# First input slabs three abreast, two gate groups inside forget slabs, and one mean-squares step moved

**Trace summary.** How to read it: one execution, slowest core, us unless ns; L and a number is a source line. 1 busy time by engine, 2 the same in 40 slices (tenths; PEclk the granted TensorE clock), 3 DMA queues, 4 the chain that set the end, 5 groups by cost and what they waited for, 6 DMA issues and landing times.

```text
span 417.8 us, 4680 instructions; the slowest of 8 cores (414.1 to 417.8 us)
## 1 busy us (share of the span) xinstructions
PE 404.3 (97%) x1918; PEld 335.8 (80%) x1918; DVE 234.8 (56%) x245; ACT 251.2 (60%) x234; POOL 56.3 (13%) x99
## 2 busy tenths in 40 slices
PE   7999999999999999999999989979999999999994
PEld 6887878888888888888888868868888888889783
DVE  2797986496696239366154142541515729488842
ACT  4694679656994486891558718374576307347611
POOL 0003680020020101003401112012000100000000
PEclk9999999999999999999999999989999999999998
DMA  7964919669359567517969995858935328636301
GB/s 207 347 206 155 188 44 236 134 115 292 65 101 207 140 144 193 116 38 147 224 133 274 205 290 124 215 104 224 246 82 151 52 50 256 229 121 195 108 0 50
DMA packets 11109, 66.94 MB, mean 160 GB/s; under 512 B 1616, under 2 KB 1616, under 8 KB 4944
## 3 DMA queue, kind: packets, MB, share of 16 engines
q0 software_dynamic: 7488, 50.33, 50.9%
q1 hardware_dynamic: 3456, 16.30, 12.1%
q10 hardware_dynamic: 144, 0.00, 0.0%
HBM read 66.11 MB, written 0.52 MB: 159 GB/s over the span
## 4 chain that ended last, share of the span: by engine, by line
PE 68%; DMA 14%; ACT 7%; DVE 6%; issue 3%; SPq 1%; DVEq 0%; POOL 0%; ACTq 0%
PE prod L1338 23%; PE prod L1350 21%; PE mix L1399 9%; PE mix L1350 6%; DMA hi<-pairs 5%; PE prod L1526 4%; DMA XC<-xT 3%; DMA lo<-pairs 3%; DMA WO<-w_out 2%; DVE H L1054 2%; DVE XC L914 2%; ACT lo L566 2%; PE mix L1437 1%; ACT WOh L818 1%; PE mix L1408 1%
## 5 line engine op out<-in xcount | busy, mean ns | idle before, releaser
L1338 PE MATMUL prod<-xh,hi 128*128 128x512 f32 x208 | 81.3, 391 | 0.0
L1338 PE MATMUL prod<-xh,lo 128*128 128x512 f32 x208 | 81.0, 389 | 0.0
L1338 PE MATMUL prod<-xl,hi 128*128 128x512 f32 x208 | 80.9, 389 | 0.0
L566 ACT ACTIVATE lo<-hi 128x2048 fp32r<-128x2048 f32 x22 | 41.8, 1909 | 43.3 <-DMA hi<-pairs 43.3
L1350 PE MATMUL prod<-hi,xh 128*128 128x512 f32 x128 | 50.5, 394 | 0.0
L1350 PE MATMUL prod<-lo,xh 128*128 128x512 f32 x128 | 49.9, 390 | 0.0
L1350 PE MATMUL prod<-hi,xl 128*128 128x512 f32 x128 | 49.8, 389 | 0.0
L1338 PEld LDWEIGHTS prod<-xh,lo 128*128 128x128 f32 x208 | 39.0, 188 | 8.2
L1338 PEld LDWEIGHTS prod<-xl,hi 128*128 128x128 f32 x208 | 39.1, 188 | 8.0
L1338 PEld LDWEIGHTS prod<-xh,hi 128*128 128x128 f32 x208 | 39.0, 188 | 7.9
L423 POOL DMA_DIRECT2D lo<-pairs x22 | 19.0, 881 | 128.6 <-ACT lo L566 128.6
(11 more groups left out here) (234 smaller groups left out, 740.8 us busy)
## 6 DMA issues: line engine op xcount, KB each, us to landing
hi<-pairs POOLq DMA_DIRECT2D x22, 1024.0 KB, 7.9
lo<-pairs POOLq DMA_DIRECT2D x22, 1024.0 KB, 9.3
WO<-w_out SPq DMA_DIRECT2D x4, 2048.0 KB, 9.9
gwh<-gates POOLq DMA_DIRECT2D x4, 512.0 KB, 7.8
gwl<-gates POOLq DMA_DIRECT2D x4, 512.0 KB, 5.3
raw<-pairs SPq DMA_DIRECT2D x3, 512.0 KB, 14.7
XC<-xT SPq DMA_DIRECT2D x3, 512.0 KB, 13.2
I<-xT SPq DMA_DIRECT2D x2, 512.0 KB, 9.4
```

The source lines that it names most:

```text
L566: A(lo[i][:], hi[i][:], ACT.Copy, scale=-1.0).then_inc(minus_high, 1)
L1338: ins = M(product(g)[:, half * HALF:(half + 1) * HALF], w[:, i % 2, k], u[:, half, k], start=(first and k == 0), stop=(last and k == KD - 1))
```

**Old kernel.**

| what | before |
|---|---|
| time, median of 3 | 419.05 us |
| the profiled execution's own time | 419.54 us |
| its span, core 2 (the slowest) | 417.8 us |
| spans of cores 0 to 7 | 414.1, 416.7, 417.8, 415.0, 417.3, 414.2, 414.7, 417.4 us |
| mean granted TensorE clock, cores 0 to 7 | 0.998, 0.990, 0.992, 0.995, 0.993, 0.992, 0.997, 0.993 |
| TensorE busy | 404.3 us (97%) |
| ScalarE busy | 251.2 us (60%) |
| VectorE busy | 234.8 us (56%) |

**Task.**

```python
u = rmsnorm(h, pre_norm_w)
lru_x, lru_gate, q, f_raw, v, hgrn_gate = split(u @ w_in)       # w_in: 1024 x 6144
xc = causal_depthwise_conv(lru_x, conv_w, conv_b)               # 4 taps
y_lru = rg_lru(xc, w_a, b_a, w_x, b_x, lam) * silu(lru_gate)    # gates: 4 blocks of 256 x 256
f = lb + (1 - lb) * sigmoid(f_raw)
o = hgrn2_chunked(silu(q), 1 - f, v, log(f))                    # 8 heads of 128
y_hgrn = rmsnorm(o, gnorm_w) * silu(hgrn_gate)
out = h + rmsnorm(concat(y_lru, y_hgrn) @ w_out, post_norm_w)
```

**Patch.** Slabs X0, X1 and X2 are multiplied side by side as x lands. Their weights lie together in memory, k by k, in six pieces; X3's follow as one load. The first two blocks of x are loaded in halves. ScalarE squares block k-2 behind block k, and the row sums stand after the seventh of eight k steps. Gate groups 3 and 4 move between the two halves of slabs F3 and F5, and the negations of several weights and the loads of F3 and V2 change places. The second mean squares come after row block 4.

```diff
-PIECES = [slice(0, 2), slice(2, 4), slice(4, 8)]
+PIECES = [slice(0, 1), slice(1, 2), slice(2, 3), slice(3, 4), slice(4, 6), slice(6, 8)]
+BESIDE = 3
+CUT_X = 2
...
 # a slab waits for the job two before it; X3 for the first x_scaled
-            return {"X": x_scaled, "V": values_ready, "F": f_scaled}[name], j + 1
+            return {"X": x_scaled, "V": values_ready, "F": f_scaled}[name], (1 if g == 3 else j + 1)
...
 # GpSimd: loads of later weights
                 high("q", 8)
                 high("q", 9)
+                high("F", 3)
                 low("q", 8)
                 low("q", 9)
-                high("F", 3)
                 low("F", 3)
                 high("V", 3)
                 high("q", 10)
+                high("V", 2)
                 low("V", 3)
                 low("q", 10)
-                high("V", 2)
                 low("V", 2)
...
 # ScalarE: start
                 high_piece(0)
                 act.wait_ge(pnw_landed, 16)
-                x_part(0)
-                x_part(1)
-                high_piece(1)
-                x_part(2)
-                x_part(3)
-                high_piece(2)
-                for k in range(4, KD):
+                for k in range(KD):
                     x_part(k)
-                square(0)
-                square(1)
-                high_half(0)
-                for k in range(2, KD):
-                    square(k)
-                high_half(1)
+                    for i, piece in enumerate(PIECES):
+                        if piece.start == k + 1:
+                            high_piece(i)
+                    if k > 1:
+                        square(k - 2)
+                square(KD - 2)
+                square(KD - 1)
+                high_fourth()
...
-                minus_part("G", 0)
                 act.wait_ge(square_sums_done, 1)
...
+                minus_part("G", 0)
                 first_tap(0)
                 first_tap(1)
...
-                minus_part("q", 1)
...
+                    if b == 0:
+                        minus_part("q", 1)
+                    elif b == NB - 2:
-                    if b == NB - 2:
                         minus_part("q", 3)
...
 # ScalarE: forget stage
+                    if h == 3:
+                        minus_part("q", 8)
+                    elif h == 5:
+                        minus_part("V", 3)
                     hist_decay(h)
                     if h == 1:
                         minus_part("q", 6)
                         minus_part("q", 7)
                         minus_part("F", 2)
-                    elif h == 2:
-                        minus_part("q", 8)
+                    elif h == 3:
                         minus_part("q", 9)
-                    elif h == 3:
                         minus_part("F", 3)
-                    elif h == 4:
-                        minus_part("V", 3)
+                    elif h == 5:
                         minus_part("q", 10)
-                    elif h == 5:
                         minus_part("V", 2)
...
 # VectorE: scaling of the first slabs
+                def first_scaled():
+                    dve.wait_ge(prod_done, 1)
+                    dve.wait_ge(squares_added, KD - 1)
+                    dve.wait_ge(rstd_ready, 1)
+                    TT(XS[:, 0:HALF], prod[0][:, 0:HALF], rstd_b[:, 0:HALF], ALU.mult)
+                    dve.wait_ge(rstd_ready, 2)
+                    scaled(1)
+                    TT(XS[:, HALF:], prod[0][:, HALF:], rstd_b[:, HALF:], ALU.mult).then_inc(x_scaled, 1)
...
 # TensorE: first products
+                    for k in range(KD - 1):
+                        piece_at(k, piece_high)
+                        for n, halves in enumerate([(0,), (1,)] if k < CUT_X else [(0, 1)]):
+                            pe.wait_ge(x_high, x_parts(k, n))
+                            for part in range(2):
+                                if part:
+                                    piece_at(k, piece_low)
+                                for j in range(BESIDE):
+                                    for half in halves:
+                                        first_product(j, k, half, first(j)[part], xh)
+                            pe.wait_ge(x_low, x_parts(k, n))
+                            for j in range(BESIDE):
+                                for half in halves:
+                                    first_product(j, k, half, first(j)[0], xl)
+                        if k == KD - 2:
+                            square_sums()
+
+                    pe.wait_ge(x_low, x_parts(KD - 1, 0))
+                    for j in range(BESIDE):
+                        wh, wl = first(j)
+                        for half in range(2):
+                            first_product(j, KD - 1, half, wh, xh)
+                            first_product(j, KD - 1, half, wl, xh)
+                            ins = first_product(j, KD - 1, half, wh, xl, last=True)
+                        ins.then_inc(prod_done, 1)
...
-                            if g == 2 and half == 0 and k == KD - 2:
-                                square_sums()
+                        if between and half == 0:
+                            between()
...
-                        slab("X", 2 * b + 2)
+                        if b:
+                            slab("X", 2 * b + 2)
                         slab("X", 2 * b + 3)
...
-                gate_group(3)
-                slab("F", 3)
+                slab("F", 3, lambda: gate_group(3))
...
-                gate_group(4)
-                slab("F", 5)
+                slab("F", 5, lambda: gate_group(4))
...
-                mean_squares(1)
                 pe.wait_ge(wout_low, 4)
                 for m in range(4, KD):
                     for cs in OUT_PARTS:
                         out_products(m, cs)
+                    if m == 4:
+                        mean_squares(1)
```

More of the change, by code:

```diff
@@ L117, in build @@
             with ExitStack() as first:
-                raw = sb("raw", [P, 2 * D], c=first)
-                raw1 = sb("raw1", [P, 2 * D], c=first)
+                raw = sb("raw", [P, 4 * D], c=first)
             hi, lo = [None] * SLOTS, [None] * SLOTS
@@ L222, in build @@
         x_landed = [sem(f"x_landed{k}") for k in range(KD)]
-        x_late_landed = sem("x_late_landed")
-        half_landed = [sem(f"half_landed{i}") for i in range(2)]
+        x_late_landed = [sem(f"x_late_landed{k}") for k in range(CUT_X)]
+        fourth_landed = sem("fourth_landed")
         piece_landed = [sem(f"piece_landed{i}") for i in range(len(PIECES))]
@@ L239, in build @@
         piece_high, piece_low = sems("piece_high piece_low")
-        half_high, half_low = sems("half_high half_low")
+        fourth_high, fourth_low = sems("fourth_high fourth_low")
         minus_high, prod_done = sems("minus_high prod_done")
@@ L282, in piece_view, with fourth_view, x_parts @@
             k = PIECES[i]
-            return t_[:, 2 * P * k.start:2 * P * k.stop].rearrange("p (s k c) -> p s k c", s=2, c=P)
+            return t_[:, BESIDE * P * k.start:BESIDE * P * k.stop].rearrange("p (s k c) -> p s k c", s=BESIDE, c=P)
+        def fourth_view(t_):
+            return t_[:, BESIDE * D:].rearrange("p (k c) -> p k c", c=P)
+        def x_parts(k, h):
+            return 2 * k + h + 1 if k < CUT_X else k + CUT_X + 1
         def xs(i):
@@ L333, in _, with block @@
             def _(sp):
-                def block(table, cs):
-                    flat = table.rearrange("p c -> (p c)")
+                def block(flat, cs):
                     return flat[P * cs.start:P * cs.stop].rearrange("(p c) -> p c", p=P)
+                first_weights = pairs[0:2].rearrange("n p c -> (n p c)")
                 def load_piece(i):
                     k = PIECES[i]
-                    cs = slice(2 * P * k.start, 2 * P * k.stop)
-                    sp.dma_start(raw[:, cs], block(pairs[0], cs)).then_inc(piece_landed[i], 16)
@@ L344, in load_half, with load_fourth @@
-                def load_half(s):
-                    cs = slice(s * D, (s + 1) * D)
-                    sp.dma_start(raw1[:, cs], pairs[1][:, cs]).then_inc(half_landed[s], 16)
-                def load_x(k):
-                    sp.dma_start(stage[k][:], xT[k]).then_inc(x_landed[k], 16)
+                    cs = slice(BESIDE * P * k.start, BESIDE * P * k.stop)
+                    sp.dma_start(raw[:, cs], block(first_weights, cs)).then_inc(piece_landed[i], 16)
+                def load_fourth():
+                    cs = slice(BESIDE * D, 4 * D)
+                    sp.dma_start(raw[:, cs], block(first_weights, cs)).then_inc(fourth_landed, 16)
@@ L351, in _ @@
+                def load_x(k):
+                    if k >= CUT_X:
+                        sp.dma_start(stage[k][:], xT[k]).then_inc(x_landed[k], 16)
+                        return
+                    for h in range(2):
+                        cs = slice(h * HALF, (h + 1) * HALF)
```

(112 more changed lines are left out.)

**Forecast.** TensorE was taken as the bound, busy 404.3 of 417.8 us. Core 4, next slowest at 414.3 us, gave 3.5 us, clock perhaps 1 us more: 419.05 - 4.5 = 414.5 us, range 412.5 to 416.6 us.

**Effect.** The edit saved 1.3% of the run time.

| what | before | after |
|---|---|---|
| time, median of the runs beside each other | 418.97 us | 413.59 us |
| ratio, 95% interval | | 0.9868 (0.9849 to 0.9886) |
| the profiled execution's own time | 419.54 us | 412.88 us |
| spans of cores 0 to 7 | 414.1 to 417.8 us | 410.1, 409.7, 409.8, 410.7, 411.1, 409.5, 410.4, 411.2 us |
| mean granted clock | 0.990 to 0.998 | 0.996 to 0.999 |

The ratio takes off 1.32%, 5.5 us. One execution of the changed kernel, at 432.21 us, had two cores at a mean granted clock of 0.93; the median above counts it and the ratio leaves it out. The spread over the cores shrank from 3.7 to 1.7 us.

The account below looks back on a forecast made before the run.

Parts of the forecast that it names:

- two such places: Forget stage: TensorE waits 2.7 us before the second gate transpose for ScalarE's keys, 2.1 us before gate groups for low parts.
- the two waits and the clock: Forget stage on the profiled core: 2.7 us key wait, 2.1 us low-part wait, 1.9 us slower matmuls; 6.7 us gained.
- The second pair of terms: Second gate transpose: 2.7 us wait for keys removed, plus 1.9 us from matmuls back at full pace.
- The start: First three slabs: about 1 us of the 1.3 us x wait removed, but VectorE's convolution chain caps the gain at 0 to 1 us.
- the account of core 4: Core 4 becomes slowest: 417.3 us minus 2.5 us group wait minus 0.5 us at the start gives 414.3 us.
- Its group wait: Core 4, forget stage: 2.5 us of waiting for the gate group's low part goes away.
- waiting for the squares of the output: Core 4: TensorE keeps its 2.1 us wait for the squares of the output.
- the 1 us for the clock: Whole kernel: clock given back adds perhaps 1 us to the gain.
- the sum: Kernel time: 419.05 us minus 4.5 us gives 414.5 us.
- The move of the mean squares: Second mean squares, placed after row block 4: changes no wait, 0 us.
- The way to a slower time: First three slabs end late, conv chain starts 2 us later, q8, q9, F3 low parts late: 420.5 us; chance slower 0.03.
- the rival: The slower outcome: late start and packed low parts reaching the second group late, 420.5 us; chance slower 0.03.

**Why the prediction came out 0.9 us high.**

The main cause of the gain of 5.5 us is the forget stage: gate groups 3 and 4 stand half a slab later, ScalarE's negations and two loads come in a new order, and TensorE no longer waits there. With that part alone the kernel took 414.83 us beside 419.15 us, ratio to the executions beside it 0.9883 (0.9855 to 0.9911), 4.9 us; with the start alone it took 417.88 us, ratio 0.9969 (0.9952 to 0.9986), 1.3 us. The forecast of 414.5 us met a measured 413.59 us.

- That TensorE can only win where it waits or loses clock, and that the forget stage holds two such places, was right. On all eight cores of the changed kernel neither gate group waits any more, and no key or gate transpose does: the stretch with group 3 takes 18.7 us everywhere (before 21.3 to 23.3 us), the one with group 4 19.6 us (before 19.6 to 24.1 us).
- For the then slowest core, core 2, the forecast was 6.7 us from the two waits and the clock: 2.1 us for the low parts, and 2.7 + 1.9 us at the second gate transpose. Its stretch with group 3 gave 2.65 us (21.34 to 18.69) and the one with group 4 gave 4.55 us (24.11 to 19.56), together 7.2 us. The second pair of terms was met to 0.1 us; the first left out 0.5 us that the stretch lost beyond its two waits even at a granted clock of 1.00.
- That placing and order work together was taken for granted, and here lies what the diff hides. With the groups moved alone the kernel was 2.1% slower: ScalarE stood at the negations of q8 and q9 until 259.4 us, and TensorE waited 5.1 us for the keys. With the order changed alone it was 1.4% slower: the adding DMAs of q8 and q9 went out late, and group 4 waited 3.8 us. With both, neither wait came: the half slab's delay is what pays for the later negations.
- The start was forecast at 0 to 1 us, capped by VectorE's convolution chain, and counted as 0.5 us for core 4. On the core that the forecast looked at this was right: its gates began at 52.97 instead of 53.07 us, with TensorE now waiting 0.9 us for VectorE. What was missed is that all cores come down to the same cap, those that had waited most for x too, core 1 from 55.27 to 52.56 us, core 4 from 53.33 to 52.24 us. By the kernel's time the start alone was worth 1.3 us.
- **The step that failed is the account of core 4**, which the forecast took for the next slowest, at 414.3 us. It ended at 411.1 us. Its group wait was put at 2.5 us, with perhaps 1 us of clock for all; the stretch gave 4.66 us: 2.5 us of wait had 2.1 us more behind it, with matmuls at a granted clock of 0.57, where cores that kept 1.00 lost only 0.5 us. It was to keep 2.1 us of waiting for the squares of the output, but waited 0.6 us: that wait is not one core's own, since with the start alone changed core 4 waited 0.5 us and core 6 1.3 us; what sets its length stays open. Against both, 1.2 us were given back in a wait nobody had forecast. The low parts of V3, q10 and V2 now go out together, at 292.9, 295.5 and 297.3 us, where V3's went at 286.6 us, and core 4 waits 1.3 us for one of them ahead of 312.25 us. With the forget stage alone changed up to 1.0 us of this wait came too, on four of eight cores.
- That the total came out within 0.9 us is in part luck. Core 4 was put 2.2 us too late even with the 1 us for the clock, but another core set the time: core 7 ended last, at 411.2 us, where the sum supposes a slowest span of 413.3 us. The two traced executions differ by 6.7 us, more than the 5.5 us of all of them.
- The move of the mean squares was forecast at 0 us. It was not run by itself; the two other parts' ratios, multiplied, leave nothing for it that could be measured.
- The way to a slower time, a late start and late low parts ahead of group 4, did not come: those parts went out at 261.7 and 264.4 us on core 2 and no half of the group waited. The run with the order alone, where they did arrive late, shows that the rival was real, and that the half slab kept it away.

**What to carry to other kernels.**

When a transfer's last step is triggered by one engine (here ScalarE's negation) and its use sits on another, place and order are one decision: give the consumer more time first, then spend that time on moving the trigger off the critical copies. A test of one alone misleads: here each alone was slower, by 2.1% and 1.4%. A change that takes a wait away from every core should be priced by the stretch on each core, at the clock it was granted, since the slowest core of the next run is another. And when three transfers are brought together to serve one wait, look for the user further down whose data was early before.

**What the runs showed of the hardware.**

The same wait of 1.8 us for group 3's second half stood on all eight cores of the kernel before. On cores 1, 3, 4 and 5 the granted clock fell to 0.57 to 0.62 over the next stretch from 244 to 248 us, on the other four it stayed at 1.00, though the wait was as long; beyond the waits themselves the stretch from key transpose 1 to 2 took 1.9 to 2.3 us more than after the change on the first four, and 0.5 us more on the others. Longer waits took the clock down each time: in the run with the groups moved alone and in the one with the negations and loads reordered alone TensorE waited 2.9 to 5.1 us by the second gate transpose and group 4, and on all sixteen cores the granted clock of the next 4 us was 0.50 to 0.65. In the kernel before the clock also did not fall at once: core 4 began again at 243.00 us at full pace, and from 244.57 us its matmuls started 0.43 us apart:

```profile
244.57 0.63 PE L1350 MATMUL mix<-hi,xh 128*128 128x512 f32 x1
245.00 0.63 PE L1350 MATMUL mix<-hi,xl 128*128 128x512 f32 x1
245.43 0.63 PE L1350 MATMUL mix<-lo,xh 128*128 128x512 f32 x1
```

Nearly twice the usual 0.23 us, this is the lower of the clock's two levels, 1.2 instead of 2.4 GHz. The Trainium skill, "TensorE: Matmul & The Clock Gate", section "What's actually happening", names the same two levels, and the trace agrees.

All eight cores ran matmuls nearly without a gap, and in the two traces from 53 to 217 us every core of the kernel before and after was granted 1.00. The Trainium skill, the same page, section "Seeing it yourself", has a peak-current limiter that takes a whole die to 13/16 of the clock (0.81) once three of its cores run dense matmuls; these traces differ, and the measurement decides. Two executions may show it, though no trace was kept of them: of 43 on one chip, one of the kernel before took 471.88 us and one of the kernel with seven matmuls in its 1.8 us wait 474.66 us, with all four cores of one die at a mean of 0.82 to 0.88. In the other 41 every core had 0.99 or more.
